# Chunk scores of a gated recurrence with half the moving columns per product

### What does this kernel compute?

```python
def step(state, inp):
    qc, kc, vc, gc = inp
    b = jnp.cumsum(gc, axis=-2)
    diff = b[:, :, :, None, :] - b[:, :, None, :, :]
    decay = jnp.exp(jnp.where(mask, diff, -jnp.inf))
    scores = jnp.einsum('bhtk,bhtsk,bhsk->bhts', qc, decay, kc)
    o = jnp.einsum('bhts,bhsv->bhtv', scores, vc) + jnp.einsum('bhtk,bhkv->bhtv', qc * jnp.exp(b), state)
    b_last = b[:, :, -1:, :]
    new_state = jnp.exp(b_last[:, :, 0, :, None]) * state + jnp.einsum('bhsk,bhsv->bhkv', kc * jnp.exp(b_last - b), vc)
    return new_state, o
```

### What does the change do?

In the levels (not in the base step) a product moves only the 64 query columns of the chunk's odd blocks, in runs of m columns with gaps of m, instead of all 128. It writes them packed, eight chunks of 64 columns, into one bank instead of two. The masked copy reads that bank contiguously. The number of products, of weight loads and of copied elements stays as it is.

```diff
 # VectorE, level
-                    sc = ps[:, bank:bank + 2, :].rearrange("p a b -> p (a b)").rearrange("p (c j two m) -> p c j two m", c=NCHUNK, two=2, m=m)
+                    sc = ps[:, bank, :].rearrange("p (c j m) -> p c j m", c=NCHUNK, m=m)
...
-                    dve.copy_predicated(dst, mk, sc[:, :, :, 1, :]).then_inc(merged, 1)
+                    dve.copy_predicated(dst, mk, sc).then_inc(merged, 1)
...
 # TensorE, base and level
-                    out_ = ps[:, bank:bank + 2, :].rearrange("p a b -> p (a b)")
                     for c in range(NCHUNK):
-                        ins = mm(out_[:, c * P:(c + 1) * P], kbuf[:, h, c * P:(c + 1) * P], qbuf[:, h, c * P:(c + 1) * P], start=True, stop=True)
+                        if kind == "base":
+                            out_ = ps[:, bank + c // 4, c % 4 * P:(c % 4 + 1) * P]
+                            right = qbuf[:, h, c * P:(c + 1) * P]
+                        else:
+                            m = step[1]
+                            out_ = ps[:, bank, c * 64:(c + 1) * 64].rearrange("p (j m) -> p j m", m=m)
+                            right = pairs(qbuf[:, h, c * P:(c + 1) * P], m)[:, :, 1, :]
+                        ins = mm(out_, kbuf[:, h, c * P:(c + 1) * P], right, start=True, stop=True)
                     ins.then_inc(step_mm, 1)
```

### What did one profiled run look like?

One profiled execution on the slowest core, in us unless ns is written; L12 is line 12 of the kernel. 1 busy time (PEld: TensorE's weight loads), 2 busy tenths in 40 slices (PEclk: granted clock), 3 DMA queues, 4 the chain that ended last, 5 costly groups with the idle time before them and its releaser, 6 DMA issues.

```text
span 1291.8 us, 14397 instructions
## 1 busy us (share of the span) xinstructions
PE 1152.3 (89%) x5344; PEld 915.0 (71%) x5344; DVE 933.2 (72%) x966; ACT 685.5 (53%) x631; POOL 256.5 (20%) x185
## 2 busy tenths in 40 slices
PE   4899989999988788999749999999999999999940
PEld 1477766777456777888747888888888888888830
DVE  4856767333577865576648988889888888888828
ACT  3564454121222031333346787777877787777835
POOL 0000000000123510000011323333233333333100
PEclk9899999999999998999679999999999999999975
DMA  9603120432301002211867999999999999999627
GB/s 351 234 1 130 66 98 33 146 136 78 125 5 68 1 2 83 97 66 66 331 234 266 378 372 390 380 377 377 381 375 367 376 382 389 388 378 394 242 113 291
DMA packets 48728, 289.55 MB, mean 224 GB/s; under 512 B 9025, under 2 KB 9265, under 8 KB 36273
## 3 DMA queue, kind: packets, MB, share of 16 engines
q1 hardware_dynamic: 32784, 247.04, 49.8%
q0 software_dynamic: 14720, 37.77, 8.1%
q10 hardware_dynamic: 1184, 4.21, 0.8%
HBM read 280.57 MB, written 25.20 MB: 237 GB/s over the span
## 4 chain that ended last, share of the span: by engine, by line
PE 80%; DVE 12%; DMA 3%; ACT 2%; issue 2%; SPq 0%; POOL 0%; POOLq 0%; DVEq 0%; ACTq 0%
PE banks L1423 21%; PE banks L1424 21%; PE banks L1425 21%; PE banks L1455 3%; PE banks L1536 3%; PE banks L1677 2%; PE banks L1613 1%; DMA buf<-in_consts 1%; PE banks L1402 1%; PE banks L1694 1%; PE banks L1505 1%; DVE buf L956 1%; DVE buf L1391 1%; DMA buf<-h_rows,buf 1%; DVE buf L968 1%
## 5 line engine op out<-in xcount | busy, mean ns | idle before, releaser
L1221 DVE TENSOR_TENSOR m_lo<-buf,w_hi 128x2048 fp32r<-128x2048 f32 x192 | 433.7, 2286 | 53.2 <-ACT w_hi L818 53.2
L818 ACT ACTIVATE w_hi<-buf 128x2048 fp32r<-128x2048 f32 x192 | 359.4, 1913 | 6.8 <-PE banks L1425 6.8
L1423 PE MATMUL banks<-w_hi,x_hi 128*128 128x512 f32 x512 | 204.0, 399 | 7.8 <-DVE x_lo L1312 7.8
L1425 PE MATMUL banks<-w_hi,x_lo 128*128 128x512 f32 x512 | 201.4, 393 | 0.0
L1424 PE MATMUL banks<-m_lo,x_hi 128*128 128x512 f32 x512 | 201.1, 393 | 0.0
L1423 PEld LDWEIGHTS banks<-w_hi,x_hi 128*128 128x128 f32 x512 | 97.6, 191 | 27.8 <-DVE x_lo L1312 8.3
L1425 PEld LDWEIGHTS banks<-w_hi,x_lo 128*128 128x128 f32 x512 | 97.1, 190 | 20.6
L1424 PEld LDWEIGHTS banks<-m_lo,x_hi 128*128 128x128 f32 x512 | 97.3, 190 | 19.4
L1423 PE MATMUL banks<-w_hi,g_hi 128*128 128x512 f32 x256 | 104.4, 408 | 1.9 <-DVE g_lo L1316 1.9
L1424 PE MATMUL banks<-m_lo,g_hi 128*128 128x512 f32 x256 | 101.5, 397 | 0.0
L1425 PE MATMUL banks<-w_hi,g_lo 128*128 128x512 f32 x256 | 101.3, 396 | 0.0
(11 more groups left out here) (263 smaller groups left out, 2097.5 us busy)
## 6 DMA issues: line engine op xcount, KB each, us to landing
buf<-in_w SPq DMA_DIRECT2D x96, 2048.0 KB, 10.5
buf<-in_w_ada POOLq DMA_DIRECT2D x16, 1024.0 KB, 5.8
buf<-in_w_in SPq DMA_DIRECT2D x6, 2048.0 KB, 9.9
buf<-in_w_ada SPq DMA_DIRECT2D x4, 2048.0 KB, 21.0
buf<-y_rows SPq DMA_DIRECT2D x8, 1024.0 KB, 12.0
buf<-in_x_t SPq DMA_DIRECT2D x2, 2048.0 KB, 13.4
buf<-in_w_out SPq DMA_DIRECT2D x2, 2048.0 KB, 9.0
buf<-in_x SPq DMA_DIRECT2D x8, 512.0 KB, 3.2
```

The source lines that it names most:

```text
L818: act.activation(w_hi[:, buf, :], m_raw[s][:, r, :], ACT.Copy).then_inc(hi_ready, 1)
L1221: dve.tensor_tensor(m_lo[s][:, r, :], m_raw[s][:, r, :], as32(w_hi[:, buf, :]), ALU.subtract).then_inc(lo_ready, 1)
L1423: mm(out_, xh, wh, start=first_, stop=False)
L1425: return mm(out_, xl, wh, start=False, stop=last_)
```

### How long did it take before?

| | |
|---|---|
| median of three executions | 1296.23 us (1293.54 to 1298.21) |
| the profiled execution | 1293.67 us, span 1291.8 us |
| TensorE busy | 1152.3 us, 89% |
| VectorE busy | 933.2 us, 72% |
| GpSimd busy | 256.5 us, 20% |
| score products (L1536), 448 matmuls | 57.6 us busy |
| masked copies of the levels (L1082), 24 | median 0.714 us each |

### Faster or slower?

The kernel now needs 1.1% more time.

The changed kernel took 1312.09 us (median of four executions, 1306.74 to 1313.81) against 1297.01 us before (four executions, 1293.54 to 1298.21). The ratio is 1.0114, with a 95% interval of 1.0084 to 1.0144: slower by 1.1%. The profiled execution took 1311.98 us, with a span of 1310.2 us. The profiled execution of the kernel before was a quick one of its kind (1293.67 us), so the two profiles lie 18 us apart, where the medians lie 15 us apart.

What follows compares the result with a forecast made beforehand. It took the score products' chain of waits between TensorE and VectorE as the bound, weight loads seeming to set the pace. 1296.2 less 0.9 gave about 1295.3 us, range 1291.0 to 1299.0 us.

Steps and rivals of the forecast that it cites:

- The weight loads set the pace, so 64 columns bring almost nothing: Score products, 361 to 462 us: a pass costs about 0.11 us with 128 columns or one; gain 0.6 to 1.2 us.
- the 0.05 us foretold: Tail of a level's last pass in the score products: about 0.05 us less for 64 fewer columns.
- The masked copy stays at 0.7 us: Masked copy in the score levels: same 128x512 elements, so its 0.7 us was expected to stay, packed or not.
- The sum is 1296.2 - 0.9: Whole kernel: 1296.2 us less 0.9 us, about 1295.3 us, below what three executions can tell apart.
- The term for the clock: TensorE's granted clock in the score stage, called doubtful: longer or more frequent falls could cost some 1.7 us each.
- this way to the other side: Clock stays at half through the levels, 424 to 464 us; kernel ends near 1308 us; slower by over 0.3% had 0.08.
- 18.7 us at full clock: Time given to the levels from 424 to 464 us, becoming up to 37 us if the clock stays at half.

### Why was the prediction wrong?

The prediction was 1295.3 us, range 1291.0 to 1299.0, with a chance of 0.08 for slower; measured were 1312.09 us.

**The main cause.** Halving the moving columns of the score products (128 to 64 for each weight load) let TensorE's granted clock fall to half and stay there through much of the score stage: 0.81 in the mean instead of 0.95, about 44 us at half clock instead of about 10. The mean clock of a whole execution was 0.926 to 0.936 in all four of the changed kernel, and 0.943 to 0.949 in nineteen of the kernel before. With the 64 columns written to the old places and VectorE's code as before, the kernel took 1311.58 us (ratio 1.0137, interval 1.0115 to 1.0160); with the same 64 columns moved twice, 128 in all, it took 1295.46 us (ratio 1.0003). So it is the number of moving columns, and neither the gaps, nor the packing, nor the copy. With the narrow products kept and one wide product added behind each level, the clock of the stage came back to 0.97. The score stage grew by 10 us, the unchanged stretch behind it (outputs, output projection, router) by 6 us.

**"The weight loads set the pace, so 64 columns bring almost nothing": held, at a given clock.** A step of 16 passes took 1.97 us instead of 2.02 us where the clock was full, the 0.05 us foretold. The Trainium skill, "TensorE: Matmul & The Clock Gate", section "LDWEIGHTS", puts a weight load at its columns divided by 1.2 in ns, 107 ns for 128. This trace agrees in the pace of loads behind each other at full clock, (1.86 - 0.19) / 15 = 0.11 us, from the rows with one moving column as from those with 128; a single load takes 0.19 us in its record. At half clock the pace was 0.21 us.

**"The masked copy stays at 0.7 us": held**, 0.717 us in the median against 0.714 us.

**"The sum is 1296.2 - 0.9": the step that failed.** The term for the clock stood in it at nothing: it held the clock as it had been and priced the danger at 1.7 us for each further fall. The runs showed 33 us more at half clock in the score stage, and a loss of 10 us there and 6 us behind it. The same property that made the gain nil, that a product of 64 columns lasts as long as one of 128, makes the engine do half the multiplying in the same time. The trace of before warned of it: the stage already had a fall to 0.81 in 9 us. The prediction named this way to the other side, with 1308 us, and gave all slower ends together 0.08. That rival had the right mechanism, and its chance was far too low. That its 1308 us came within 4 us is in part luck. Its "18.7 us at full clock" for the levels from 424 to 464 us is the busy time from 435 to 464 us alone, 5.44 + 13.30 us, and 5.44 us of that were at a mean clock of 0.81; from 424 us on the levels were busy for 24.9 us. And the clock did not stay at half from 424 to 464 us: windows of 11, 9 and 20 us had means of 0.76, 0.50 and 0.76, which is 24 of 40 us at half. The low clock reached from about 430 to 453 us and again from about 466 to 479 us, past that stretch and into the output products, and code behind the stage that the change never touched lost 6 us more.

**How far the clock explains the sum.** 43.7 - 10.5 = 33 us more at half clock would cost at most half of that, 16.6 us, were the chain all on TensorE; the stage lost 10 us. The rest probably lay beside VectorE's work, which no row shows apart. In the stretch behind, 0.86 over 197 us against 0.88 over 191 us is 55 against 46 us at half, at most 5 us of the 6. These are estimates from means given to two digits. The stretch behind took 197 us in the changed kernel and 195 us with the 64 columns in the old places; it took 192 to 194 us at a clock of 0.89 to 0.90 where the columns were moved twice, were cut in every other chunk only, or were made up by one wide product behind each level. That is one profile for each kernel, and 195 and 194 us are close: the stretch seems to follow the score stage, and what decides each single fall in it stays open.

**The busy share does not foretell the clock.** In the changed kernel TensorE was busy 9.00 of 9.00 us between 435 and 444 us, at a granted clock of 0.50. The Trainium skill, "TensorE: Matmul & The Clock Gate", section "What's actually happening", says that the clock gate goes by how busy the engine has been recently. The runs here agree only if busy is not taken as the profile's busy time: that share was higher in the slow stage (98.70 of 115 us, 86%) than in the same stage before (86.56 of 105 us, 82%), as a pass at half clock counts as busy for twice as long. Idle time does not tell the two kernels apart either: the 64 passes at 416.65 us followed 3.72 us of idling in the changed kernel, and with the columns moved twice they followed 3.73 us, and both took 10.3 us; the kernels parted only behind that. Both started again at 429 us after 2.2 us of idling and fell to half clock by 430 us; the second was back at full clock by 434 us, and the first stayed at half until about 453 us. Why the wider products bring the clock back is told by no row; that they do is what the runs show.

### What carries over to other kernels?

When a product is bound by its weight loads, taking moving columns away buys only the tail of its last pass (0.05 us a step here), and it can cost TensorE its full clock. In a stage that alternates with VectorE, and where the clock already falls now and then, that can be many times the gain: 15 us here, where about 1 us was hoped for. This is shown on one kernel. Before taking such columns out, read the granted clock of the stage and not only the busy share. Columns that are computed for nothing may be paying for the clock: here the 64-column form with the same copies took 1311.58 us, and the 128-column form 1295.52 us.

### What did the runs show of the hardware?

- The response was far from proportional: with the columns halved in every other chunk the kernel lost 2.1 us, with all halved 16.1 us.
- The weight loads slow down with the clock: 32 passes of 64 columns took 3.68 us at full clock and 7.06 us just behind, at half. Being bound by weight loads did not shelter this stage from the clock.
- The clock can be held up by work that has nothing to do with the chain: one wide product behind each level brought the stage from 0.81 to 0.97, with the narrow products unchanged, at about 22 us of added work on TensorE.
- Reading the moving operand in runs of m columns with gaps of m, or twice through a repeated index, cost nothing that shows (1295.46 us against 1295.52 us).
